# Dilated value tiles computed in natural token order and regrouped by DMA within SBUF

## The edit

All groups make eight value tiles of 128 consecutive tokens. ScalarE copies each to rope_in, and SyncE moves its rows to v_dil in the group's order by DMA: two copies a tile in group 0, four in group 1, eight in group 2. Each copy into rope_in waits for the moves, or the swaps, of the unit before. The banks are counted so that the first gate unit keeps its bank.

```diff
-    def value_tiles(g):
-        if g:
-            return [(t, group_toks(g, t)) for t in range(TT)]
-        starts = [0] + [P * t - HD for t in range(1, TT)] + [S - P]
-        return [(t, spread(s_, 1)) for t, s_ in enumerate(starts)]
+    def value_moves(g, t):
+        if g == 0:
+            if t == 0:
+                return [(slice(0, P), 0, 0), (slice(HD, P), 1, 0)]
+            if t == TT - 1:
+                return [(slice(0, HD), t, HD), (slice(0, P), TT, 0)]
+            return [(slice(0, HD), t, HD), (slice(HD, P), t + 1, 0)]
+        if g == 1:
+            return [(slice(r, P, 4), 2 * r + t // 4, 32 * (t % 4)) for r in range(4)]
+        return [(slice(r, P, 8), r, 16 * t) for r in range(8)]
...
-    D_UNITS = [(g, kind, t) for g in range(3) for kind in "kvq"
-               for t in range(len(value_tiles(g)) if kind == "v" else 2 * 4)]
+    D_UNITS = [(g, kind, t) for g in range(3) for kind in "kvq" for t in range(TT)]
...
+    def moved_before(u):
+        swaps = 64 * rope_units(u)
+        return swaps, sum(16 * len(value_moves(g, t)) for g, kind, t in D_UNITS[:u] if kind == "v")
...
-        return (u + 2) % 3
+        return (u - N_D) % 3
...
+        def move_values(u):
+            g, _, t = D_UNITS[u]
+            sp.wait_ge(*after("d_read", u + 1))
+            if g and t == 0:
+                sp.wait_ge(*after("d_valued", d_step(g, 0)))
+            for rows, tile, r0 in value_moves(g, t):
+                n_rows = len(range(*rows.indices(P)))
+                sp.dma_start(vd[r0:r0 + n_rows, tile, :], ts[rows, :]).then_inc(sem("v_moved"), 16)
...
-            if done and done[3] != "v":
-                swap_halves(done[0])
+            if done:
+                (move_values if done[3] == "v" else swap_halves)(done[0])
...
-                    toks = value_tiles(g)[t][1]
-                    pairs = [(toks(a, k), b[:, s, k, :]) for a, b in ((h2h, wh), (h2h, wl), (h2l, wh))]
+                    pairs = [(a[:, k, P * t:P * t + P], b[:, s, k, :]) for a, b in ((h2h, wh), (h2h, wl), (h2l, wh))]
...
-                pe.wait_ge(*after("d_read", D_UNITS.index((g, "q", 0))))
+                pe.wait_ge(*after("v_moved", moved_before(D_UNITS.index((g, "q", 0)))[1]))
...
-                    if g:
-                        act.wait_ge(*after("d_valued", d_step(g, 0)))
                 act.wait_ge(*after("d_done", u + 1))
-                if kind == "v":
-                    act.activation(vd[:, t, :], ps[:, d_bank(u), :], ACT.Copy).then_inc(sem("d_read"), 1)
-                else:
-                    if r:
-                        act.wait_ge(*after("swapped", 64 * r))
-                    act.activation(ts[:], ps[:, d_bank(u), :], ACT.Copy,
-                                   scale=HD ** -0.5 if kind == "q" else 1.0).then_inc(sem("d_copied"), 1)
+                if u and D_UNITS[u - 1][1] == "v":
+                    act.wait_ge(*after("v_moved", moved_before(u)[1]))
+                elif u:
+                    act.wait_ge(*after("swapped", moved_before(u)[0]))
+                act.activation(ts[:], ps[:, d_bank(u), :], ACT.Copy,
+                               scale=HD ** -0.5 if kind == "q" else 1.0).then_inc(sem("d_read" if kind == "v" else "d_copied"), 1)
```

More of the change, by code:

```diff
@@ L125, in hybrid_blocks_kernel @@
         "values_copied": (("swa_out", 16), ("d_out", 48)),
-        "pool_in_out": (("pool_c", 80), ("pool_spill", 64)),
+        "pool_in_out": (("pool_c", 80), ("pool_spill", 64), ("v_moved", 1792)),
     }
```

## The program it belongs to

```python
DIL_CONFIGS = ((128, 1), (512, 4), (2048, 16))

def dilated_group(q, k, v, dilation, side):
    B, S, H, D = q.shape
    L = S // dilation
    ...
    def to_sub(t):
        t = t.reshape(B, L, dilation, H, D).transpose(0, 2, 3, 1, 4)
        return jnp.pad(t, ((0, 0), (0, 0), (0, 0), (0, Lp - L), (0, 0)))
    ...
    p = jnp.exp(s - m)
    den = jnp.sum(p, axis=-1)
    o = jnp.einsum('brhnqk,brhnkd->brhnqd', p.astype(v.dtype), vb).astype(jnp.float32) / den[..., None]
    ...

def dilated_mixture(q, k, v, positions):
    q = rope(q.reshape(B, S, DIL_HEADS, DIL_HEAD_DIM), positions)
    k = rope(k.reshape(B, S, DIL_HEADS, DIL_HEAD_DIM), positions)
    v = v.reshape(B, S, DIL_HEADS, DIL_HEAD_DIM)
    for g, (window, dilation) in enumerate(DIL_CONFIGS):
        sl = slice(g * DIL_HEADS_PER_GROUP, (g + 1) * DIL_HEADS_PER_GROUP)
        o, lse = dilated_group(q[:, :, sl], k[:, :, sl], v[:, :, sl], dilation, window // (2 * dilation))
    ...
```

## Where the time went without the edit

| | |
|---|---|
| time, median of 2 runs | 1741.66 us (1741.03 to 1742.29) |
| the profiled execution's own time | 1741.51 us |
| its span | 1739.7 us |
| TensorE busy | 1696.8 us (98%) |
| ScalarE busy | 589.5 us (34%) |
| VectorE busy | 796.1 us (46%) |
| chain that ended last | PE 88%, DVE 3%, DMA 3%, SPq 2%, ACT 2% |
| value and key/query projections, L1191 | in the trace from 571.3 to 1134.8 us |

### Its profile

One profiled execution on the slowest core, in us unless ns is written; L12 is line 12 of the kernel. 1 busy time (PEld: TensorE's weight loads), 2 busy tenths in 40 slices (PEclk: granted clock), 3 DMA queues, 4 the chain that ended last, 5 costly groups with the idle time before them and its releaser, 6 DMA issues.

```text
span 1739.7 us, 22473 instructions
## 1 busy us (share of the span) xinstructions
PE 1696.8 (98%) x8753; PEld 1418.2 (82%) x8753; DVE 796.1 (46%) x1214; ACT 589.5 (34%) x1339; POOL 511.1 (29%) x400
## 2 busy tenths in 40 slices
PE   6999999999999999999999999998999999999998
PEld 5778778889878787888978889786888898988886
DVE  4340355345243213554166541645430888864724
ACT  4201356335333112441134310442112777751111
POOL 6116033023332333021230224015122744634310
PEclk9999999999999999999999999998999999999999
DMA  5104011134157422113231232217455535226332
GB/s 201 50 38 132 13 61 63 55 117 128 61 192 279 133 62 56 52 49 78 61 83 37 66 85 61 69 39 246 144 202 172 151 84 135 56 67 204 103 120 97
DMA packets 103482, 178.33 MB, mean 103 GB/s; under 512 B 20648, under 2 KB 40272, under 8 KB 103248
## 3 DMA queue, kind: packets, MB, share of 16 engines
q1 hardware_dynamic: 64640, 95.38, 19.9%
q10 hardware_dynamic: 38736, 81.51, 13.5%
HBM read 115.56 MB, written 48.69 MB: 94 GB/s over the span
## 4 chain that ended last, share of the span: by engine, by line
PE 88%; DVE 3%; DMA 3%; SPq 2%; ACT 2%; issue 1%; ACTq 0%; POOL 0%; DVEq 0%; POOLq 0%
PE ps L1191 19%; PE ps L1105 14%; PE ps L810 14%; PE ps L1355 5%; PE ps L1042 5%; PE ps L1295 5%; PE ps L1239 4%; PE ps L944 4%; PE ps L1325 3%; PE ps L1308 3%; PE ps L1207 3%; PE ps L865 2%; PE ps L1220 2%; DMA rope_swapped<-rope_in 2%; PE ps L996 2%; SPq L606 1%
## 5 line engine op out<-in xcount | busy, mean ns | idle before, releaser
L697 POOL TENSOR_SCALAR w_hi<-w_stage 128x1024 fp32r<-128x1024 f32 (+3 forms) x140 | 129.5, 933 | 1020.2 <-PE ps L1191 355.3
L704 POOL TENSOR_TENSOR w_lo<-w_stage,w_hi 128x1024 fp32r<-128x1024 f32 (+3 forms) x140 | 270.4, 1939 | 8.9
L1105 PE MATMUL ps<-h2T_hi,w_hi 128*128 128x512 f32 x384 | 155.2, 404 | 2.2 <-ACT gate_tiles L1605 2.2
L1191 PE MATMUL ps<-h2T_hi,w_hi 128*128 128x512 f32 x384 | 156.2, 407 | 0.7 <-ACT gate_tiles L1602 0.7
L1105 PE MATMUL ps<-h2T_lo,w_hi 128*128 128x512 f32 x384 | 153.4, 400 | 0.0
L1105 PE MATMUL ps<-h2T_hi,w_lo 128*128 128x512 f32 x384 | 152.6, 397 | 0.0
L1191 PE MATMUL ps<-h2T_hi,w_lo 128*128 128x512 f32 x384 | 152.5, 397 | 0.0
L1191 PE MATMUL ps<-h2T_lo,w_hi 128*128 128x512 f32 x384 | 151.3, 394 | 0.0
L1729 ACT ACTIVATE probs_dil<-probs_dil,dil_stats_out 128x256 f32<-128x256 f32 (+2 forms) x192 | 87.6, 457 | 135.3 <-DVE dil_stats_out L2278 135.3
L1295 PE MATMUL ps<-k_mla,q_mla 128*128 128x512 f32 x384 | 104.3, 407 | 0.0
L2366 DVE TENSOR_REDUCE small<-ps 128x1 f32<-128x1024 f32 x64 | 77.7, 1214 | 55.6 <-PE ps L1295 55.4
(11 more groups left out here) (295 smaller groups left out, 3828.2 us busy)
## 6 DMA issues: line engine op xcount, KB each, us to landing
w_stage<-in_w_in SPq DMA_DIRECT2D x76, 512.0 KB, 3.8
rope_swapped<-rope_in SPq DMA_DIRECT2D x192, 64.0 KB, 2.0
w_stage<-in_w_out SPq DMA_DIRECT2D x16, 512.0 KB, 3.7
gate_scr<-gate_tiles ACTq DMA_DIRECT2D x16, 512.0 KB, 3.2
gates<-gate_scr ACTq DMA_DIRECT2D x32, 256.0 KB, 3.5
dil_scr<-dil_out SPq DMA_DIRECT2D x96, 64.0 KB, 1.7
dil_nums<-dil_scr ACTq DMA_DIRECT2D x24, 256.0 KB, 3.7
x_back<-in_x ACTq DMA_DIRECT2D x8, 512.0 KB, 3.8
```

Source lines behind the costliest of these rows:

```text
L697: last = nc.gpsimd.tensor_scalar(hi_, raw_, 1.0, 0.0, ALU.mult, ALU.add)
L704: last = nc.gpsimd.tensor_tensor(lo_, raw_, hi_.bitcast(F32), ALU.subtract)
L1105: m = pe.matmul(ps[:, gate_bank(u), :], a[:, s, k, P * m_:P * m_ + P], b[:, k, COLS * n:COLS * n + COLS], start=(k == 0 and j == 0), stop= ...
L1191: m = pe.matmul(bank, a, b, start=(k == 0 and i == 0), stop=(k == KT - 1 and i == 2))
```

## Forecast, written ahead of the run

TensorE was taken to bound the dilated stage. The ninth unit's -5.6 us and group 2's lateness of +13.5 us made +7.9, taken as +6 for overlap: 1748 us, within 1735 to 1757.

## On the chip

New time over old: 1.0093, so slower.

The changed kernel takes 1758.65 us (median, 1753.02 to 1762.86), the one before 1742.3 us in the runs beside it: a ratio of 1.0093, 95% interval [1.0077, 1.0109], about 16.4 us slower. The profiled execution has a span of 1756.3 us, against 1739.7 before. TensorE is busy for 3.0 us less (1693.8 against 1696.8 us), so the time has gone into waits.

The account below looks back on a forecast made before the run.

Parts of the forecast that it names:

- The ninth unit saves 5.6 us: Group 0 of the dilated stage: the change removes its ninth value unit, saving 5.6 us.
- Moves of groups 0 and 1 hide behind the matmuls: Value tiles through rope_in: periods of 3.2 us in group 0 and 4.4 in group 1, hidden behind 5.6 us of matmuls.
- Group 2's period is longer than its matmuls: Group 2's value tiles: copy, seven issue times, landing and about 0.1 us make a 6.8 us period, longer than the matmuls.
- The first value copy starts late: Group 2's start: the first value copy waits for the last key's swap, until about 1036.9 instead of 1035.31.
- The query chain regains about 1 us: Group 2, from first query copy to scores: about 1 us of the 14.7 us lateness regained, so some 13.5 reach TensorE.
- -5.6 + 13.5 = +7.9 us; I take +6, since the wait overlaps some work: Whole kernel: ninth unit's saving plus group 2's lateness at TensorE gives +7.9 us, lowered to +6 for overlap.
- The forecast of 2.1 us from the natural tiles in group 2: Group 2's value matmuls: no strided reading of value weights, saving up to 8 x 0.26 = 2.1 us.
- The way to the other side: If small moves issue nearer 0.507 us and later steps absorb most lateness, only the removed unit counts: 1736 us.

## Review

### Why the kernel became slower, and where the prediction fell short

The main cause: in group 2 each value tile is moved by eight DMAs, issued one after another on one queue out of a single buffer. That holds the buffer for 7.07 us a tile, where the matmuls of a tile take 5.62. The queries, which use the same buffer, come late. TensorE waits 7.9 us in six pieces for a free PSUM bank, and then 13.89 us at group 2's first scores for the second rotated query tile, where it waited 1.53 us before. With those eight DMAs split over two queues, and all else as in the changed kernel, the time was 1738.9 instead of 1758.65 us.

- **The ninth unit saves 5.6 us: right.** Group 0's first query copy came 5.7 us earlier. With group 2's values copied directly and the moves kept in groups 0 and 1, the kernel took 1737.05 us, against 1742.3 or 1741.4 us before in two sets of runs: 5.3 or 4.4 us. That this is so near 5.6 is in part luck: in its trace group 2's first scores began 7.1 us earlier than before, counted from the first matmul of the stage, and a later wait of 9.01 instead of 4.47 us gave some of it back.
- **Moves of groups 0 and 1 hide behind the matmuls: right.** The forecast periods were 3.2 us in group 0 and 4.4 in group 1; group 1's was 4.60 us. Splitting group 1's four moves into eight, with the same bytes, made its period 7.01 us and the kernel 22.8 us slower: the number of issues decides, not the data.
- **Group 2's period is longer than its matmuls: right, 7.07 us against a forecast of 6.8.** Issues begin 0.63 us apart on the queue, not 0.59, as each is followed by 0.04 us; over seven that is 0.3 us a tile. One tile took 8.11 us, as one of its issues took 1.65. The eight together took 57.7 us, where 54.4 were forecast: 3.3 us.
- **The first value copy starts late: right, but mis-sized.** Forecast from the old trace was 1036.9, 4.45 us after the last key's copy; once the 5.6 us saved earlier are taken off, that is 1031.3. It came at 1034.20, 9.32 us after that copy, and only 2.9 us later than forecast because the copy itself came 2.0 us earlier. The forecast let the last key's swap be issued right behind its copy. It was issued 3.69 us after the copy began, since VectorE first had to be done with the tile before in rope_swapped (one of its two steps took 2.41 us), and it landed 3.71 us after its last issue instead of 2.0. With two queues most of this late start remained (8.75 us) and the kernel lost almost nothing, so it hurts only where the following period is too long to make it up.
- **"The query chain regains about 1 us": it lost 0.7.** From the first query's copy to the first scores 13.42 us passed, against 12.70 before. VectorE's multiply in between took 2.01 us instead of 1.18.
- **"-5.6 + 13.5 = +7.9 us; I take +6, since the wait overlaps some work": this is the step that failed.** The 13.5 us stand for group 2's lateness when it reaches TensorE. The first scores began 16.05 us late with the ninth unit's 5.6 us already taken off, so that term came to 21.7 us. Of the 8.1 us that it was short, 2.9 are the start, 3.3 the period and 1.9 the query chain (1.2 forecast as regained or idle anyway, 0.7 lost). And nothing was overlapped, so the 1.9 us taken off for that were wrong too: in TensorE's program the scores stand ahead of the next projection, and it idled until the query was there.
- **A term that was not in the sum: the clock.** During the idle time the granted clock fell to 0.50 of full speed and stayed there for the first matmuls behind it, which started 0.43 us apart instead of 0.23. That made 16.05 us into 18.25 at the next scores. The Trainium skill's page "TensorE: Matmul & The Clock Gate" (What's actually happening) gives the idle state as 1.2 GHz and the busy one as 2.4 GHz; the trace agrees with its 0.50 and 1.00.

The sum then reads: 6 forecast, 1.9 for the overlap that was not there, 8.1 for the lateness and 2.2 for the clock make 18.2 us, and 16.6 of them are left at the end of the span. About half of the 1.6 us given back is a wait of 0.88 us at 1452.67 that the changed trace does not have. The other half lies between 1204 and 1350 us of the old trace; the clock behind a wait of 4.5 us there was 0.52 of full speed before and 0.72 after, but that this is the cause is not shown.

The forecast of 2.1 us from the natural tiles in group 2 was right as a saving of matmul time: with two queues a value unit took 5.62 us, with the strided operand 5.88, eight times 0.26 us. It is worth nothing in the changed kernel, where TensorE waits for the query anyway.

The total of +16.4 us is therefore some -5 us from the rest of the change, chiefly the ninth unit, and about +21.6 us from group 2's moves (1758.65 - 1737.05). The way to the other side, that later steps absorb the lateness, did not happen: behind the first scores TensorE is busy for 81.8 of the 84 us from 1112 to 1196, and the one wait in them, 2.20 us, stood there before too.

### What to carry to other kernels

Cost a chain of small DMAs by count, not bytes: issue spacing times the number, plus one landing, plus the copy that fills the buffer, against the time the producer needs for the next tile. If that is longer, split the issues over two queues before adding a buffer: here the first brought back 19.8 of 21.6 us, the second 12.7. And when an in-order engine will wait, count the whole lateness, and for TensorE the slow matmuls behind it, rather than assume that part of it overlaps.

### What the runs showed of the hardware

A move's landing hardly depends on its size, as the changed kernel's DMA issues show (queue, count, KB each, median us from issue to landing):

```profile
v_dil<-rope_in SPq DMA_DIRECT2D x64, 32.0 KB, 2.0
...
v_dil<-rope_in SPq DMA_DIRECT2D x2, 256.0 KB, 2.6
```

Eight times the bytes cost 0.6 us more, while each further issue cost 0.63 us of the queue.

Two queues run the issues at the same time: four on ScalarE took 2.72 us beside four on SyncE. The Trainium skill, "DMA: Bandwidth & Descriptors" (Issuing engines are not separate DMA queues), says that starting DMAs on several engines only saves the time to initiate them, "which is usually small relative to the DMA itself". The first half agrees with the trace, where the period fell from 7.07 to 4.87 us with the eight issues split over two queues; the second does not hold here, where initiating took 4.9 of each 7.07 us.

VectorE's multiply of 0.69 us took 2.41 us while GpSimd was writing w_lo (after, about 1025 us):

```profile
1024.28 2.40 POOL L717 TENSOR_TENSOR w_lo<-w_stage,w_hi 128x1024 fp32r<-128x1024 f32 x1
1024.82 2.41 DVE L2266 TENSOR_TENSOR rope_swapped<-rope_swapped,sin_table_T 128x512 f32<-128x512 f32 x1 [2.77 <-DMA rope_swapped<-rope_in]
```

At 1096.42 us it took 2.01 us, again beside such a write (1095.54 to 1097.88). The coincidence is seen; that one slowed the other was not tested.
